# Squares ahead of a short copy, copies ahead of later squares, and three waits in the weight queue of a hybrid decoder layer

## The chip, the cores and the metric

The kernel runs on one Trainium2 chip, on all 8 of its cores at once; each core computes half of one of four sequences (1024 tokens of its own). The metric is the device time of the slowest core, in microseconds, as a median over runs. The engines of a core are named as in the profile: PE (TensorE), DVE (VectorE), ACT (ScalarE), POOL (GpSimd) and SP (SyncE), with POOLq and SPq for their queues of DMA issues.

## The reference

```python
hn = rms_norm(h, pre_norm_w)                 # h = meta tokens, then x; 2048 channels
z = hn @ w_in + b_in                         # 2048 -> 5120 columns, 40 blocks of 128
x_lru, g_lru = z[..., :1024], z[..., 1024:2048]
u_conf, g_conf = z[..., 2048:4096], z[..., 4096:]
xc = causal_depthwise_conv(x_lru, w4, b4)    # width 4
y_lru = rg_lru(xc, ...) * silu(g_lru)        # gated linear recurrence over time
y_conf = conformer_conv(u_conf, ...) * silu(g_conf)  # u*sigmoid(u), conv 31, LN, swish, 1024x1024
y = concatenate([y_lru, y_conf]) @ w_out
out = h + rms_norm(y, post_norm_w)           # rms_norm: x * rsqrt(mean(x*x) + eps) * w
```

## The kernel before

Every core holds two stretches of tokens: its **own** 1024 (8 tiles of 128) and a **prefix** of 1040 that it needs for the recurrence. The stage that the change touches brings these in. Tiles are numbered 0 to 16 in the order in which they are loaded: 0 to 5 are own tiles, 6 (`HALO`) is a short tile of the prefix's last 32 tokens, 7 and 8 are the last two own tiles, 9 to 16 are the rest of the prefix.

Each tile i passes through a chain over four engines. SP's queue loads x (`load_x(i)`, four buffers `xs`; a buffer is free once tile i-4 has been squared and scaled). ACT forms the sum of squares (`squares(i)`), DVE adds epsilon (`prep(i)`), ACT takes the root (`root(i)`), DVE takes the reciprocal and multiplies by it and by the norm's weight into one of three `hnb` buffers (`scale(i)`), PE turns the tile with 16 transposes (`transposes(i)`, line 329) into two PSUM banks, and ACT and DVE each copy one bank into `hnt` or `hntp` (`copy_t(i)` on both, ACT line 652, DVE line 896). The transposes of tile i wait for `hnb` of tile i and for both copies of the tile before.

Between the transposes PE multiplies: the columns of `u_conf` are done in this stage, j = 0 to 7, each with a block `ub(j)` and a block `ua(j)` of w_in against both halves of the own tokens (`ub(j,0)`, `ua(j,0)`, `ub(j,1)`, `ua(j,1)`) and `halo(j)` against the 32 tokens; all of these are line 338. A block of 512 columns is 16 matmuls. ACT puts a sigmoid on each ub (`sigmoid_b`, `sigmoid_h`), DVE multiplies it by ua (`glu`, `glu_h`). Own tiles are multiplied as they arrive (j = 0, 1, and the first half of j = 2); the prefix tiles are turned within j = 2 to 6, where `T_AT` says: tile 9 in j = 2, tiles 10 and 11 in j = 3 (after `ub(3,1)` and after `ua(3,1)`), 12 and 13 in j = 4, 14 and 15 in j = 5, 16 in j = 6.

Nothing reorders this at run time. Each engine has one hand-written list of instructions that it goes through in order, and an instruction whose semaphore is missing holds everything behind it on that engine. The lists of ACT and of DVE for this stage are what the change edits. The third list is that of POOL, which issues the loads of w_in's 40 blocks (`load_win(q)`, line 1213, a cast to bf16 on the way): blocks 0 to 9 have a slot each, block q from 10 on reuses the slot of an earlier block and waits until PE is through with it. Blocks 10 to 15 serve `ub`/`ua` of j = 5, 6 and 7. Semaphore `d_x[k]` counts the landings of x tiles k, k+4, k+8, ..., 16 for each.

Of the kernel before, what the change touches and what calls it, by code (L numbers as in the profile page):

```python
# [137 lines left out]
def build_program():  # L138
# [39 lines left out]
    with stack:  # L178
# [458 lines left out]
        def _(e):  # L637
            def squares(i):
                e.wait_ge(d_x[i % 4], 16 * (i // 4 + 1))
                if i > 0:  # L640
                    e.wait_ge(S.a_sq, i)
                n = rows(i)
                e.activation(out=JK[0:n, :], in_=XS[i % 4][0:n, :], func=AF.Square, accum_out=SQ[i]).then_inc(S.a_sq, 1)  # L643

            def root(i):
                e.wait_ge(S.v_sd, i + 1)
                e.activation(out=SD[i], in_=SD[i], func=AF.Sqrt).then_inc(S.a_sd, 1)

            def copy_t(i):
                e.wait_ge(S.t_tr, i + 1)  # L650
                dst, n = tr_dst(i, 0)
                e.activation(out=dst, in_=PST[TB][:, :, 0:n], func=AF.Copy).then_inc(S.a_tr, 1)  # L652
# [8 lines left out]
            def sigmoid_h(j):  # L661
                e.wait_ge(S.t_ubh, j + 1)
                if j >= 2:
                    e.wait_ge(S.v_vh, j - 1)
                e.activation(out=SG[j % 2][:, 0:32], in_=PSB[4][:, 0:32], func=AF.Sigmoid,
                             bias=vcol("b_in", 24 + j)).then_inc(S.a_ubh, 1)
# [15 lines left out]
            copy_t(5)  # L682
            root(6)
            squares(7)
            copy_t(6)
            root(7)
            sigmoid_b(2, 0)
            squares(8)
            copy_t(7)
            root(8)  # L690
            squares(9)
            copy_t(8)
            sigmoid_b(0, 1)
# [13 lines left out]
            root(12)  # L707
            for j in (3, 4):
                sigmoid_b(j, 0)
                squares(13 + 2 * (j - 3))  # L710
                sigmoid_b(j, 1)
                copy_t(10 + 2 * (j - 3))
                squares(14 + 2 * (j - 3))
                copy_t(11 + 2 * (j - 3))
                sigmoid_h(j)
                root(13 + 2 * (j - 3))
                root(14 + 2 * (j - 3))
            sigmoid_b(5, 0)
# [136 lines left out]
        def _(e):  # L855
# [22 lines left out]
            def prep(i):  # L878
                e.wait_ge(S.a_sq, i + 1)
                e.tensor_scalar(out=SD[i], in0=SQ[i], scalar1=1.0 / D, scalar2=EPS, op0=ALU.mult,  # L880
                                op1=ALU.add).then_inc(S.v_sd, 1)

            def scale(i):
                n = rows(i)
                e.wait_ge(S.a_sd, i + 1)
                e.reciprocal(out=RS[i], in_=SD[i]).then_inc(S.v_rs, 1)
                if i >= 3:
                    e.wait_ge(S.t_tr, i - 2)
                e.wait_ge(S.v_rs, i + 1)
                e.scalar_tensor_tensor(out=HNB[i % 3][0:n, :], in0=XS[i % 4][0:n, :], scalar=RS[i], in1=NPRE[0:n, :],  # L890
                                       op0=ALU.mult, op1=ALU.mult).then_inc(S.v_hb, 1)

            def copy_t(i):
                e.wait_ge(S.t_tr, i + 1)
                dst, n = tr_dst(i, 8)
                e.tensor_copy(out=dst, in_=PST[TB + 1][:, :, 0:n]).then_inc(S.v_tr, 1)
# [12 lines left out]
            def glu_h(j):  # L909
                e.wait_ge(S.t_uah, j + 1)  # L910
                e.wait_ge(S.a_ubh, j + 1)
                if j >= 3:
                    e.wait_ge(d_vd[j % 3], 16 * (j // 3))
                e.scalar_tensor_tensor(out=V[j % 3][:, :, 0:4], in0=PSB[5][:, 0:32].rearrange("p (n q) -> p q n", q=8),
                                       scalar=vcol("b_in", 16 + j),
                                       in1=SG[j % 2][:, 0:32].rearrange("p (n q) -> p q n", q=8),
                                       op0=ALU.add, op1=ALU.mult).then_inc(S.v_vh, 1)
                e.wait_ge(S.v_vh, j + 1)
                e.tensor_scalar(out=V[j % 3][:, :, 0:2], in0=V[j % 3][:, :, 0:2], scalar1=vcol("flag"), scalar2=None,
                                op0=ALU.mult).then_inc(S.v_vfix, 1)  # L920
# [13 lines left out]
                scale(i)  # L934
            glu(0, 0)
            glu(1, 0)
            for i in range(6, 9):
                prep(i)
                copy_t(i - 1)
                scale(i)  # L940
            glu(2, 0)
            copy_t(8)
            prep(9)
# [16 lines left out]
            for j in (3, 4):  # L960
                i = 13 + 2 * (j - 3)
                glu(j, 0)
                prep(i)
                copy_t(10 + 2 * (j - 3))
                glu(j, 1)
                prep(i + 1)
                copy_t(11 + 2 * (j - 3))
                glu_h(j)
                scale(i)
                scale(i + 1)  # L970
            glu(5, 0)
# [235 lines left out]
        @block.gpsimd  # L1207
        def _(e):
            def load_win(q):
                if q >= 10:  # L1210
                    sem, v = win_free(S, win_prev(q))
                    e.wait_ge(sem, v)
                e.dma_start(out=WIN[win_slot(q)], in_=win_d[WIN_COL[q]]).then_inc(d_win[win_slot(q)], 16)  # L1213

            def load_wout(cc):
                e.dma_start(out=WOUT[cc], in_=wout_d[cc * 128:(cc + 1) * 128, :]).then_inc(d_wout[cc // 4], 16)

            def cast_xc(own, j, t):
                t0, n = (OT if own else PT)[t]
                e.wait_ge(S.v_xc, chain_n(own, j, t))  # L1220
                e.tensor_copy(out=(XCBO if own else XCBP)[:, t0:t0 + n],  # L1221
                              in_=(XO if own else XP)[:, t0:t0 + n]).then_inc(S.p_xcb, 1)

            def taps(g4):
                if g4 >= 2:
                    e.wait_ge(S.t_c31, g4 - 1)
                e.dma_start(out=DG[g4 % 2], in_=taps_d[g4].rearrange("p (a b) -> p a b", b=16)).then_inc(d_dg[g4 % 2], 16)

            e.iota(iota_i, pattern=[[1, 128]], base=0, channel_multiplier=-1).then_inc(S.p_iota, 1)
            e.iota(iota_b, pattern=[[16, 8], [0, 16]], base=0, channel_multiplier=-1).then_inc(S.p_iota, 1)  # L1230
            e.wait_ge(S.d_vecs, 16)
            load_win(0)
            e.wait_ge(S.d_x0, 16)
            load_win(1)
            for q in range(2, NWIN):
                e.wait_ge(d_win[q - 2], 16)
                load_win(q)
            e.wait_ge(S.d_x0, 48)
            for q in range(NWIN, 10):
                load_win(q)  # L1240
            e.dma_start(out=wga, in_=wga_d).then_inc(S.d_wga, 16)
            e.dma_start(out=wgx, in_=wgx_d).then_inc(S.d_wgx, 16)
            e.dma_start(out=dg4, in_=dg4_d).then_inc(S.d_dg4, 16)
            for q in range(10, 22):
                if q == 19:
                    e.wait_ge(S.v_hb, 17)
                    e.wait_ge(S.a_sq, 17)
                    taps(0)
                    taps(1)
                load_win(q)  # L1250
            for j in range(8):
                if j > 0:
                    cast_xc(True, j - 1, 0)
                    cast_xc(True, j - 1, 1)
                if j < 7:
                    taps(2 * j + 2)
                load_win(23 + 2 * j)
                cast_xc(False, j, 0)
                cast_xc(False, j, 1)
                cast_xc(False, j, 2)  # L1260
                load_win(22 + 2 * j)
                if j == 2:
                    load_wout(0)
                if j < 7:
                    taps(2 * j + 3)
            e.wait_ge(S.t_xp, 24)
            for ci in range(8):
                e.dma_start(out=PW[ci], in_=pw_d[ci * 128:(ci + 1) * 128, :]).then_inc(S.d_pw, 16)

            cast_xc(True, 7, 0)  # L1270
            cast_xc(True, 7, 1)
            load_win(38)
            load_win(39)
            e.wait_ge(S.t_sq, 16)
            load_wout(1)
            e.wait_ge(S.t_cv, 40)
            load_wout(2)
            load_wout(3)
            e.wait_ge(S.t_gx, 40)
            load_wout(4)  # L1280
            e.wait_ge(S.t_gc, 6)
            load_wout(5)
            for m in range(4):
                e.wait_ge(S.t_gc, 2 * (3 + m) + 2)
                load_wout(6 + m)
                if m < 3:
                    e.wait_ge(S.t_t1, 2 * m + 2)
                    load_wout(10 + 2 * m)
                    load_wout(11 + 2 * m)
# [151 lines left out]
```

## Time and profile before

| what | value |
|---|---|
| median of 3 runs | 627.17 us (626.92 to 627.7) |
| the profiled execution | 625.91 us, of which the slowest core's span 624.4 us |
| spans of the 8 cores | 618.7 to 624.4 us |
| PE busy | 585.0 us, 94% of the span |
| DVE, ACT, POOL busy | 51%, 49%, 14% |
| chain that ended last | PE 70%, DVE 9%, ACT 8%, DMA 6%, issue 5% |
| DMA, busy share of its 16 engines | 0.9 or more in most slices from 16 us to 125 us |

The page has the busy time of every engine, the span in 40 slices with PE's granted clock, the chain of work that ended last, and the costliest groups of instructions. Times in a timeline are microseconds from the start of the core's span. Line 338 is the helper of all projections of this stage, so single steps are told apart by their place in time. The profiled execution's own time lies 1.26 us under the median of the runs.

### The profile page before, as it was taken

The numbers are of one execution on the slowest core, as the hardware profiler recorded it, in microseconds if no ns is written. First come the engines' busy times: TensorE is split into PE (matmuls) and PEld (weight loads), VectorE is DVE, ScalarE is ACT, GpSimd is POOL, SyncE is SP. The second block draws the span as 40 slices with busy tenths as digits, with TensorE's granted clock in tenths as the row PEclk, the third lists the DMA queues.
The fourth block names the chain that finished last, engine by engine and source line by source line (L and its number), as shares of the span: only waits on it lengthen the run. The fifth ranks groups of instructions, "written<-read, shape, count | busy, mean of one in ns | idle before, by whom it ended". The sixth has DMA issues, their size and how long they took to land.

```text
span 624.4 us, 11050 instructions; the slowest of 8 cores (618.7 to 624.4 us)
## 1 busy us (share of the span) xinstructions
PE 585.0 (94%) x3928; PEld 321.4 (51%) x3928; DVE 319.2 (51%) x467; ACT 305.7 (49%) x468; POOL 85.5 (14%) x129
## 2 busy tenths in 40 slices
PE   4578897999999999999999999999999999999995
PEld 1567754555555555555555555454555444444442
DVE  4256454551124293939383848478635624434443
ACT  2357674642125648484848484727995003222221
POOL 1102010000112131404131312152120000000000
PEclk9999998999999999999999999999999999999998
DMA  7999999924899453455344444259999402533352
GB/s 178 236 224 251 242 210 251 228 53 87 154 163 163 76 102 57 95 100 96 67 88 75 78 76 77 36 78 175 165 175 177 177 1 76 195 134 135 135 179 91
DMA packets 30406, 83.56 MB, mean 134 GB/s; under 512 B 11249, under 2 KB 11377, under 8 KB 26993
## 3 DMA queue, kind: packets, MB, share of 16 engines
q0 software_dynamic: 11952, 43.52, 40.7%
q1 hardware_dynamic: 18402, 39.34, 20.0%
q8 instruction: 33, 0.54, 0.4%
q14 instruction: 19, 0.16, 0.1%
HBM read 115.82 MB, written 10.55 MB: 202 GB/s over the span
## 4 chain that ended last, share of the span: by engine, by line
PE 70%; DVE 9%; ACT 8%; DMA 6%; issue 5%; DVEq 0%; POOL 0%; ACTq 0%; SPq 0%; POOLq 0%
PE ps L338 35%; PE ps L613 18%; PE ps L604 4%; PE ps L493 3%; DMA xs<-xp 3%; PE ps L466 3%; PE ps L329 2%; DVE hnb L890 2%; DMA win<-w_in_r 2%; DVE ip L1038 2%; ACT L765 1%; DVE ip L1033 1%; ACT xmp L765 1%; DVE xmp L1018 1%; ACT rp L760 1%
## 5 line engine op out<-in xcount | busy, mean ns | idle before, releaser
L338 PE MATMUL ps<-hnt,win 128*128 128x512 bf16 (+2 forms) x1488 | 263.9, 333 | 8.2 <-ACT hnt L652 3.6
L338 PEld LDWEIGHTS ps<-hnt,win 128*128 128x128 bf16 x1488 | 127.2, 99 | 120.3 <-issue 10.1
L848 ACT ACTIVATE jk<-ps 128x512 bf16<-128x512 f32 x32 | 19.1, 597 | 108.9 <-PE ps L613 108.6
L338 PE MATMUL ps<-hntp,win 128*128 128x346 bf16 (+2 forms) x576 | 66.1, 266 | 0.4 <-issue 0.3
L613 PE MATMUL ps<-wout,yl 128*128 128x512 bf16 x256 | 60.0, 379 | 0.0
L613 PE MATMUL ps<-wout,yc 128*128 128x512 bf16 x256 | 60.0, 379 | 0.0
L338 PEld LDWEIGHTS ps<-hntp,win 128*128 128x128 bf16 x576 | 42.9, 97 | 20.7 <-issue 0.6
L1213 POOL DMA_DIRECT2D win<-w_in_r x36 | 19.2, 534 | 197.6 <-PE ps L338 165.7
L643 ACT ACTIVATE jk<-xs 128x2048 bf16<-128x2048 f32 (+1 forms) x17 | 32.4, 1907 | 27.2 <-DMA xs<-xo 16.1
L1181 DVE TENSOR_TENSOR outt<-ps,npost 128x512 f32<-128x512 f32 x32 | 22.0, 689 | 44.8 <-ACT jk L848 44.7
L890 DVE SCALAR_TENSOR_TENSOR hnb<-xs,vecs,npre 128x2048 bf16<-128x2048 f32 (+1 forms) x17 | 40.0, 2351 | 1.8
L613 PEld LDWEIGHTS ps<-wout,yl 128*128 128x128 bf16 x256 | 25.1, 98 | 30.2
L613 PEld LDWEIGHTS ps<-wout,yc 128*128 128x128 bf16 x256 | 25.0, 98 | 30.2
L777 ACT ACTIVATE ccb<-c 128x512 bf16<-128x512 f32 x16 | 10.1, 632 | 55.7 <-DVE c L1068 55.7
L1221 POOL CAST xcbp<-xmp 128x346 bf16<-128x346 f32 (+1 forms) x24 | 31.0, 1293 | 27.8 <-DVE xmp L1018 27.7
L329 PE MATMUL ps<-ident,hnb 128*128 128x128 bf16 (+1 forms) x272 | 19.7, 231 | 13.1 <-DVE hnb L890 10.0
L466 PE MATMUL ps<-xl,dg__59 128*128 128x512 bf16 (+2 forms) x160 | 31.9, 338 | 0.0
L338 PE MATMUL ps<-hnt,wine 128*128 128x512 bf16 x128 | 28.9, 385 | 0.0
L903 DVE SCALAR_TENSOR_TENSOR v<-ps,vecs,sg 128x512 bf16<-128x512 f32 x16 | 11.8, 748 | 33.1 <-PE ps L338 27.1
L742 ACT ACTIVATE rp<-ps,vecs 128x346 f32<-128x346 f32 (+1 forms) x24 | 13.2, 552 | 30.4 <-DVE vecs L1047 16.1
L604 PE MATMUL ps<-st,pw 128*128 128x512 bf16 x128 | 27.8, 379 | 0.0
L329 PEld LDWEIGHTS ps<-ident,hnb 128*128 128x128 bf16 (+1 forms) x272 | 17.6, 105 | 18.0 <-issue 16.4
(125 smaller groups left out, 706.4 us busy)
## 6 DMA issues: line engine op xcount, KB each, us to landing
win<-w_in_r POOLq DMA_DIRECT2D x36, 512.0 KB, 7.8
dg<-taps POOLq DMA_DIRECT2D x16, 640.0 KB, 7.7
xs<-xo SPq DMA_DIRECT2D x8, 1024.0 KB, 12.4
xs<-xp SPq DMA_DIRECT2D x8, 1024.0 KB, 15.3
wout<-w_out POOLq DMA_DIRECT2D x16, 512.0 KB, 14.5
xe<-xo SPq DMA_DIRECT2D x8, 1024.0 KB, 5.3
out<-outt SPq DMA_DIRECT2D x32, 256.0 KB, 2.1
vd<-v SPq DMA_DIRECT2D x8, 264.0 KB, 11.8
```

Source lines behind the costliest of these rows:

```text
L329: ins = e.transpose(out=PST[TB + k // 8][:, k % 8, 0:n], in_=HNB[i % 3][0:n, k * 128:(k + 1) * 128], identity=ident[0:n, 0:n])
L338: ins = e.matmul(out, lhsT=WIN[win_slot(q)][:, k, :], rhs=rhs(k), start=(k == 0), stop=(k == KT - 1))
L466: ins = e.matmul(b[:, 0:n], lhsT=dg4[:, j * 4 + k, :], rhs=XL[j % 2][:, o + k:o + k + n], start=(k == 0), stop=(k == 3))
L493: ins = e.matmul(PSB[5][:, 128 * i:128 * i + 128], lhsT=DG[g4 % 2][:, 40 * i + 8 * m:40 * i + 8 * m + 8, :].rearrange("p a b -> p (a b)"), ...
L604: ins = e.matmul(PSB[PW_BANK[m % 8]], lhsT=PW[ci][:, co * 128:(co + 1) * 128], rhs=ST[:, ci, 4 * hh:4 * hh + 4, :].rearrange("p a b -> p ( ...
L613: return e.matmul(PSB[(i % 2) * 4 + dsl], lhsT=y[:, cc % 8, i * 128:(i + 1) * 128], rhs=WOUT[cc][:, dsl * 512:(dsl + 1) * 512], start=(cc ...
L643: e.activation(out=JK[0:n, :], in_=XS[i % 4][0:n, :], func=AF.Square, accum_out=SQ[i]).then_inc(S.a_sq, 1)
L848: e.activation(out=JK2, in_=PSB[(i % 2) * 4 + dsl], func=AF.Square, accum_out=OSQ[i][:, dsl:dsl + 1]).then_inc(S.a_osq, 1)
L890: e.scalar_tensor_tensor(out=HNB[i % 3][0:n, :], in0=XS[i % 4][0:n, :], scalar=RS[i], in1=NPRE[0:n, :], op0=ALU.mult, op1=ALU.mult).then_i ...
L1181: e.tensor_tensor(out=OUTT[i % 2][:, sl], in0=PSB[(i % 2) * 4 + dsl], in1=NPOST[:, sl], op=ALU.mult).then_inc(S.v_on, 1)
L1213: e.dma_start(out=WIN[win_slot(q)], in_=win_d[WIN_COL[q]]).then_inc(d_win[win_slot(q)], 16)
L1221: e.tensor_copy(out=(XCBO if own else XCBP)[:, t0:t0 + n], in_=(XO if own else XP)[:, t0:t0 + n]).then_inc(S.p_xcb, 1)
```

## The change

Three things are edited. **First**, around the short tile 6: ACT now does `squares(8)` and `root(7)` before the copy of tile 6, and `root(8)` right behind that copy, ahead of `sigmoid_b(2, 0)`; DVE does `prep(8)` before `scale(7)`, and `scale(7)` before the copy of tile 6. **Second**, in j = 3 and 4: ACT does the copy of tile 10 (12) before `squares(13)` (`squares(15)`), and the copy of tile 11 (13) and `sigmoid_h` before `squares(14)` (`squares(16)`); DVE's `prep`s move accordingly. **Third**, POOL waits before block 10 of w_in for x tile 12, before block 12 for x tile 13, and before block 14 for x tile 14.

```diff
@@ ACT
             squares(7)
+            squares(8)
+            root(7)
             copy_t(6)
-            root(7)
+            root(8)
             sigmoid_b(2, 0)
-            squares(8)
             copy_t(7)
-            root(8)
             squares(9)
@@ ACT
             for j in (3, 4):
                 sigmoid_b(j, 0)
-                squares(13 + 2 * (j - 3))
                 sigmoid_b(j, 1)
                 copy_t(10 + 2 * (j - 3))
-                squares(14 + 2 * (j - 3))
+                squares(13 + 2 * (j - 3))
                 copy_t(11 + 2 * (j - 3))
                 sigmoid_h(j)
+                squares(14 + 2 * (j - 3))
                 root(13 + 2 * (j - 3))
                 root(14 + 2 * (j - 3))
@@ DVE
-            for i in range(6, 9):
-                prep(i)
-                copy_t(i - 1)
-                scale(i)
+            prep(6)
+            copy_t(5)
+            scale(6)
+            prep(7)
+            prep(8)
+            scale(7)
+            copy_t(6)
+            scale(8)
+            copy_t(7)
             glu(2, 0)
@@ DVE
             for j in (3, 4):
                 i = 13 + 2 * (j - 3)
                 glu(j, 0)
-                prep(i)
                 copy_t(10 + 2 * (j - 3))
                 glu(j, 1)
-                prep(i + 1)
+                prep(i)
                 copy_t(11 + 2 * (j - 3))
                 glu_h(j)
+                prep(i + 1)
                 scale(i)
                 scale(i + 1)
@@ POOL
             for q in range(10, 22):
+                if q in (10, 12, 14):
+                    e.wait_ge(d_x[(q - 10) // 2], 64)
                 if q == 19:
```

## Rows read from the trace of the kernel before

**Rows 1.** Spans and mean granted clock of two of the 8 cores.
```profile
core 1: 624.4 us, clock 0.995
...
core 6: 623.4 us, clock 0.997
```

**Rows 2.** Waits of PE, core 1, 60 to 180 us: total, times, longest.
```profile
PE ps L329 <- ACT hntp L652: 3.1, 1, 3.1
PE ps L329 <- DVE hnb L890: 2.2, 2, 1.8
```

**Rows 3.** Timeline of PE, core 1: start, length, what, [idle before <- releaser].
```profile
63.66 1.05 PE L329 MATMUL ps<-ident,hnb 128*128 128x128 bf16 x16 [1.76 <-DVE hnb L890]
...
70.43 1.05 PE L329 MATMUL ps<-ident,hnb 128*128 128x128 bf16 x16 [0.48 <-DVE hnb L890]
...
105.51 1.67 PE L329 MATMUL ps<-ident,hnb 128*128 128x128 bf16 x16 [3.14 <-ACT hntp L652]
...
118.86 1.06 PE L329 MATMUL ps<-ident,hnb 128*128 128x128 bf16 x16
...
123.20 1.06 PE L329 MATMUL ps<-ident,hnb 128*128 128x128 bf16 x16
...
124.91 10.52 PE L338 MATMUL ps<-hnt,win 128*128 128x512 bf16 x48
```

**Rows 4.** Timeline of ACT, core 1, around the short tile and around tile 13.
```profile
55.02 1.90 ACT L643 ACTIVATE jk<-xs 128x2048 bf16<-128x2048 f32 x1
...
60.38 0.20 ACT L647 ACTIVATE vecs<-vecs 128x1 f32<-128x1 f32 x1
...
65.85 1.28 ACT L647 ACT_TABLE_LOAD   x1
...
101.77 1.91 ACT L643 ACTIVATE jk<-xs 128x2048 bf16<-128x2048 f32 x1 [5.79 <-DMA xs<-xp]
...
104.25 1.01 ACT L652 ACTIVATE hntp<-ps 128x1024 bf16<-128x1024 bf16 x1
107.81 1.91 ACT L643 ACTIVATE jk<-xs 128x2048 bf16<-128x2048 f32 x1 [2.56 <-DMA xs<-xp]
...
112.22 0.30 ACT L647 ACTIVATE vecs<-vecs 128x1 f32<-128x1 f32 x2
```

**Rows 5.** Timeline of DVE, core 1, the same two places.
```profile
60.11 0.29 DVE L896 COPY hntp<-ps 128x256 bf16<-128x256 bf16 x1 [2.23 <-PE ps L329]
...
60.94 2.35 DVE L890 SCALAR_TENSOR_TENSOR hnb<-xs,vecs,npre 128x2048 bf16<-128x2048 f32 x1
...
115.32 2.35 DVE L890 SCALAR_TENSOR_TENSOR hnb<-xs,vecs,npre 128x2048 bf16<-128x2048 f32 x1
117.59 0.74 DVE L903 SCALAR_TENSOR_TENSOR v<-ps,vecs,sg 128x512 bf16<-128x512 f32 x1
...
120.02 0.69 DVE L896 COPY hntp<-ps 128x1024 bf16<-128x1024 bf16 x1 [1.62 <-PE ps L329]
```

**Rows 6.** Granted clock of core 1 in one us (0.50, before DMA share and GB/s).
```profile
107.00:108.00 1.00, 1.00 (x35) 0.97 (x34) 0.00 (x0) 0.19 (x1) 0.00 (x0) 0.50 1.07 242
```

**Rows 7.** Timeline of PE, core 6, which kept its clock.
```profile
105.89 1.05 PE L329 MATMUL ps<-ident,hnb 128*128 128x128 bf16 x16 [2.96 <-ACT hntp L652]
117.95 1.06 PE L329 MATMUL ps<-ident,hnb 128*128 128x128 bf16 x16
```

**Rows 8.** x tiles 8, then 13 and 14, on core 1: issue, then time to landing.
```profile
L1300 SPq DMA_DIRECT2D xs<-xo x1: 328/328/328, 47.3 to 47.3; - x1
DMA to landing us min/median/max: 7.0/7.0/7.0
...
L1300 SPq DMA_DIRECT2D xs<-xp x2: 332/332/333, 84.9 to 88.0; - x2
DMA to landing us min/median/max: 16.7/18.2/19.6
```

**Rows 9.** First of six w_in blocks issued from 77.8 us: its time to landing.
```profile
DMA to landing us min/median/max: 20.3/20.3/20.3
```

## The prediction, made before the changed kernel was run

> **What bounds the kernel now.** I read the spans and clocks of the cores first, then the page's engine shares and chain, then who kept PE waiting in the stage that is edited, and only then the timelines of PE, ACT and DVE around the longest of these waits. PE is busy for 94% of the span and the chain that ended last is mostly PE, so a microsecond taken off PE's idle time early is a microsecond off the end, unless PE finds another wait later. The slowest core is core 1, and core 6 is 1.0 us behind it [rows 1]. In the stretch from 60 to 180 us PE of core 1 waits for only two things that matter: 3.1 us once for an ACT copy, and twice for DVE's scaled tile, 2.2 us together [rows 2]. I write T7 for the transposes of tile 7, and so on. The timeline puts the two waits of 1.76 and 0.48 us ahead of T7 and T8, and the 3.14 us ahead of T11 [rows 3].
>
> What holds T11 is seen on ACT: it stood 5.79 us in `squares(13)` for the landing of x tile 13, did the 1.91 us of squares, a sigmoid, and then at 104.25 the copy of tile 10, which T11 wants and which had nothing to do with tile 13 [rows 4]. That the copy's input was long there is plain from PE's list: T10 was followed by `ua(3,1)`, a third of a group of 10.5 us [rows 3], and only then did PE wait. What holds T7 is `root(7)`, at 60.38 behind the copy of the short tile, though tile 7 had been squared by about 57 [rows 4].
>
> PE paid more than the wait: after it the granted clock was 0.50 of full, its lower level of 1.2 GHz [rows 6]. From T11 to T12 core 1 took 118.86 - 105.51 = 13.35 us [rows 3], while core 6, which had waited 2.96 us and kept 2.4 GHz, took 117.95 - 105.89 = 12.06 us for the same work [rows 7]. So the clock cost core 1 another 1.29 us.
>
> **First part: T7 and T8.** Nothing is added or taken away but for the order. Tile 8 was on its way from 47.3 and landed at 54.3 [rows 8], so `squares(8)` can follow `squares(7)` at once. Squares begin at 55.02; two of them at 1.90 and some 0.2 for reading each sum out (the length of the smallest ACT instruction, 0.20) end at 59.2 [rows 4]. `root(7)` then starts at 59.25 in place of 60.38. From root to the scale was 60.94 - 60.38 = 0.56, the scale takes 2.35 [rows 4, 5]: it ends at 62.15 in place of 63.3. Now DVE's copy of the short tile, 0.29 [rows 5], comes behind it, and T7 needs that too: 62.4. From the end of a copy to PE's start is 105.51 - 105.26 = 0.25 [rows 3, 4], so T7 starts at 62.7, not at 63.66: 0.95 us less. The least and the most are 0.8 (everything a little later) and 1.15 (the scale alone decides, 0.37 behind its end as before). T8 waited 0.48 behind PE's own work. Its scale now follows the short copy, since `root(8)` is done on ACT right behind ACT's short copy: 62.4 + 0.3 + 2.35 = 65.0, while PE gets there at 70.43 - 0.48 - 0.95 = 69.0. So 0.48 goes entirely. **Sum: 1.43 us.** Two table loads of ACT (1.28 each, the one at 65.85 and the next sigmoid's [rows 4]) fall away as well, because both roots now stand ahead of the sigmoid; PE waited for neither, so I count nothing.
>
> The Trainium skill, "ScalarE: Activation LUTs", section "What ACT_TABLE_LOAD costs", puts a change of set at 2.66 us, a load of 1.283 and a drain of 1.38. Here the load took 1.28 and nothing idle stands between it and the root; by the page ACT would win 5.3 us rather than 2.6, and the time would be the same by either, as ACT isn't what PE waits for there.
>
> **Second part: T11.** Three waits to check, one for each thing T11 wants. ACT's copy of tile 10 (1.01) now follows `sigmoid_b(3,1)` and T10; PE has 3.5 us of `ua(3,1)` ahead of T11, so it is ready in time. DVE's copy (0.69) stands behind `glu(3,0)` (0.74) [rows 5]: together 1.4, ready too. Tile 11 is scaled before, as `scale(11)` and `scale(12)` are ahead of all this. So the 3.14 us go, and with a PE that doesn't stop the 1.29 of clock go with them: 4.43 on core 1, and 2.96 on core 6 [rows 2, 3, 7]. The least for the clock term is 0 (it falls elsewhere), the most 1.29.
>
> **What is late next.** `squares(13)` moves behind the copy of tile 10, and still waits for tile 13. Behind it on ACT are the copy of tile 11, `sigmoid_h(3)`, `squares(14)`, both roots. T12 wants the copy of tile 11, but PE has three blocks of work first, over 10 us [rows 3]. T13 is the tight one: it wants DVE's copy of tile 12, which stands behind `scale(13)`, `scale(14)` and `glu(4,0)`, and these behind the roots, and the roots behind `squares(14)`, so behind the landing of tile 14 at 88.0 + 19.6 = 107.6 [rows 8]. Before, squares began at 107.81 and the roots at 112.22, with a copy and a sigmoid between them [rows 4]; now only the read-out and the table load are, so the roots come at 107.81 + 1.91 + 0.2 + 1.28 = 111.2. From roots to the second scale was 115.32 - 112.22 = 3.10; then 2.35, the 0.74 of glu, the copy's 0.69 and 0.25 to PE [rows 4, 5]: 118.3, or 10.7 behind the landing. PE would be at T13 at 123.20 - 1.43 - 3.14 - 1.29 = 117.34 [rows 3]. If tile 14 lands as before, PE waits 0.95 us. But tiles 13 and 14 are issued once tiles 9 and 10 are scaled, and that hangs on PE's halo work, 1.43 us earlier: landing 106.2, T13 free at 116.9, no wait. I take none, and keep 0.95 for the range. T15 stands in the same way to tile 16, with both its ends moved alike.
>
> **Third part: POOL.** The waits hold `load_win(10)` to (15), and in POOL's list everything behind them (blocks 16 on, the conv31's taps), until tile 14 has landed, 107.6 at the latest. The blocks were issued from 77.8; the first landed 20.3 later, at 98.1 [rows 9], and is wanted at 124.9 by `ub(5,0)` [rows 3]. Even were it issued only at tile 12's landing, it has over 20 us of cover; if that cover were gone, each us of lateness would be a us of PE. Blocks 12 to 15 are wanted one and two passes of j later, some 17 us each (118.86 to 124.91 and on [rows 3]). What is behind in POOL's list waits for PE work past 140 us anyhow. So the wait costs 0. What can it give? x tile 13 took 16.7 us [rows 8] while a lone tile 8 took 7.0. But the first of the six blocks needed 20.3 us because older transfers of POOL's queue (the gates' and conv4's weights) were still ahead of it [rows 9]; that queue has work with or without block 12 until after 104 us, when tile 13 has landed. I count 0; the bound on the other side is that all x lands sooner and T13 has more room, worth at most the 0.95 that I didn't charge.
>
> The Trainium skill, "DMA: Bandwidth & Descriptors", section "Queues, rings and completion order", says that each DMA engine takes turns between the queue rows for which it has work. By that rule to hold back requests that stand behind others in their own row frees nothing for x; it speaks against this part having an effect, and the sum is the same with it.
>
> **Sum.** Core 1: 1.43 + 3.14 + 1.29 = 5.9, from 624.4 to 618.5. Core 6: 1.43 + 2.96 = 4.4, from 623.4 to 619.0 [rows 1, 2, 3, 7]. The slowest is then core 6, 5.4 us below the old slowest. Against the profiled execution that is 625.91 - 5.4 = 620.5; its median of runs lay 1.26 higher, at 627.17, so 621.8.
>
> **Rivals.** (a) The wait moves: PE, early now, stops at T13 or T15 for scales and copies behind a late x tile. For it: the room is only 0.4 us by the sum above. Against it: the landings move too. Stalls of 1 to 2.7 on the slowest cores, the clock included, leave 2.7 to 4.4: 624.5 at the low end. (b) Nothing measurable: T7 and T11 find the next requirement just as late, for example DVE's copy behind a longer list, and only what doesn't matter moves: 626.5. Against it is that each requirement above comes over 1 us early. (c) Slower: tile 14's landing slips. T13 is free 10.7 behind it, so from a landing at 112.5 on the whole 5.9 of core 1 is eaten, and at 114 it is 1.5 us slower: 628.7. It would take x to get a smaller share than the 16.7 us a tile of before; the third part works the other way, so I give it little. (d) More: x is really relieved by the held blocks and the clock never drops on any core: 620.4.
>
> **Chances.** Forecast 0.66; (a) 0.17; (b) 0.09; (c) 0.05; (d) 0.03. The bound of 0.2% is 1.25 us, about what a measurement of this kernel can tell from no change. Faster by more: forecast, (a) and (d), 0.86; within: (b), 0.09; slower: (c), 0.05. The range from 620.0 to 625.4 takes in the forecast with its bounds (0.95 and the clock's 1.29 on one side, 0.95 and 0.2 for T7 on the other), (d) and most of (a).
>
> **What would show it.** PE's timeline: the wait ahead of T7 falls from 1.76 to 0.8 and that ahead of T8 to nothing; no wait ahead of T11 and a granted clock of 1.0 behind it; T11 to T12 takes 12.06 on every core. ACT: `squares(13)` still stands for its tile, but behind the copy. If instead a wait of a microsecond shows ahead of T13 or T15, it is (a); if PE waits for a w_in block in j = 5 to 7, the third part was mis-costed. Tile 13 should land some 16 us behind its issue, as before; 10 or less would prove the third part at work. The forecast is wrong if the removed idle time turns up anywhere between 120 and 180 us.

## The result, and the profile after

| | before | after |
|---|---|---|
| median of the runs | 627.43 us (4 runs) | 619.73 us (3 of 4 runs) |
| profiled execution | 625.91 us | 619.98 us |
| slowest span of 8 cores | 624.4 us | 618.4 us |
| mean span of the 8 cores | 621.9 us | 615.3 us |

Now and then an execution runs in a slower state of the chip, one of the changed kernel's four among them (722.85 us), and the medians here leave such executions out; with it the changed kernel's would be 619.86.

The changed kernel takes 0.9867 of the time before, with a 95% interval of 0.9839 to 0.9895. Compared a second time (run e7 below), it was 0.9885 (0.9866 to 0.9905), 619.58 beside 626.83 us. So it is 7.2 to 7.7 us faster, where 5.4 was forecast, with 620.0 as the lower end of the range, missed by 0.1 to 0.4 us: the sign was right, the size too small.

Waits of PE on the slowest core, now core 3, in the stretch from 60 to 180 us (total, times, longest), which answer to [rows 2]:

```profile
PE ps L338 <- issue: 0.5, 2, 0.3
PE ps L329 <- DVE hntp L896: 0.5, 1, 0.5
```

The wait for ACT's copy is gone, and of the two waits for the scaled tile one is left, at 0.5 us, and now it is DVE's copy of the short tile that ends it. The timeline of PE on that core (start, length, what, idle before), beside [rows 3]:

```profile
61.15 0.56 PE L329 MATMUL ps<-ident,hnb 32*128 32x32 bf16 x16
...
64.09 1.05 PE L329 MATMUL ps<-ident,hnb 128*128 128x128 bf16 x16 [0.49 <-DVE hntp L896]
...
70.22 1.06 PE L329 MATMUL ps<-ident,hnb 128*128 128x128 bf16 x16
...
102.15 1.06 PE L329 MATMUL ps<-ident,hnb 128*128 128x128 bf16 x16
114.22 1.06 PE L329 MATMUL ps<-ident,hnb 128*128 128x128 bf16 x16
118.56 1.06 PE L329 MATMUL ps<-ident,hnb 128*128 128x128 bf16 x16
```

T11 (102.15) follows PE's work without a gap, and from T11 to T12 it is 114.22 - 102.15 = 12.07 us, the length at 2.4 GHz (12.06 or 12.07 on every core); the granted clock of the ten microseconds behind 100 is 1.00:

```profile
100.00:110.00 10.00, 10.00 (x88) 5.52 (x87) 2.41 (x7) 6.17 (x7) 2.11 (x4) 1.00 1.02 245
```

ACT's timeline shows both edits at work, beside [rows 4]: two squares back to back and a root behind them, and later the copy of tile 10 (98.96) ahead of the squares of tile 13 (100.11); the wait for tile 14 is still there (2.51 us) and now holds nobody up:

```profile
56.82 1.89 ACT L643 ACTIVATE jk<-xs 128x2048 bf16<-128x2048 f32 x1
...
58.90 1.91 ACT L643 ACTIVATE jk<-xs 128x2048 bf16<-128x2048 f32 x1
...
60.81 0.19 ACT L647 ACTIVATE vecs<-vecs 128x1 f32<-128x1 f32 x1
...
98.96 1.02 ACT L652 ACTIVATE hntp<-ps 128x1024 bf16<-128x1024 bf16 x1
100.11 1.91 ACT L643 ACTIVATE jk<-xs 128x2048 bf16<-128x2048 f32 x1
...
107.01 1.91 ACT L643 ACTIVATE jk<-xs 128x2048 bf16<-128x2048 f32 x1 [2.51 <-DMA xs<-xp]
```

To see where the time went I split each core's span at the starts of its transposes. Means over the 8 cores, in us, worked out from the timelines:

```
             start to T6   T6 to T8   T8 to T16   T16 to the end   span
before          57.8         11.0       80.4          472.7        621.9
after           57.9          9.1       76.9          471.5        615.3
difference       0.0         -1.9       -3.5           -1.2         -6.6
```

The profiled pair alone has less to show, 624.4 to 618.4 on the slowest core, because the slowest core of the changed kernel's execution reached T6 1.7 us later (61.15 beside 59.44), ahead of anything that the change moves; from T6 to the end it is 7.7 us shorter.

The last difference was not forecast at all. Nearly all of it has one place. In the last pass of the main loop, j = 7, POOL casts `xmp` for PE's gates while DVE runs a long scan. Before (core 1):

```profile
402.73 1.07 DVE L1018 TENSOR_SCALAR xmp<-ps,vecs 128x348 f32<-128x348 f32 x2
...
403.71 2.28 DVE L1038 TENSOR_TENSOR_SCAN ip<-rp,ip 128x1024 f32<-128x1024 f32 x1
403.75 2.94 POOL L1221 CAST xcbp<-xmp 128x348 bf16<-128x348 f32 x2 [2.87 <-DVE xmp L1018]
...
406.52 0.31 PE L476 MATMUL ps<-xcbp,wga 128*128 128x348 bf16 x1 [1.49 <-POOL xcbp L1221]
```

After (core 3; five lines were added to the file, so line 1018 is now 1023, 1038 is 1043 and 1221 is 1226):

```profile
397.67 1.07 DVE L1023 TENSOR_SCALAR xmp<-ps,vecs 128x348 f32<-128x348 f32 x2
...
398.38 2.89 POOL L1226 CAST xcbp<-xmp 128x348 bf16<-128x348 f32 x2 [2.28 <-DVE xmp L1023]
...
398.65 2.35 DVE L1043 TENSOR_TENSOR_SCAN ip<-rp,ip 128x1024 f32<-128x1024 f32 x1
...
400.09 0.31 PE L476 MATMUL ps<-xcbp,wga 128*128 128x348 bf16 x1
...
402.61 0.31 PE L476 MATMUL ps<-xcbp,wga 128*128 128x346 bf16 x1 [0.33 <-DVE xmp L1023]
```

Before, POOL began its cast 0.04 us behind the start of DVE's scan, 1.02 us behind that of DVE's evacuation, and PE waited 1.49 us for it. After, it began 0.71 us behind the evacuation and 0.27 ahead of the scan; PE had no wait for this cast and one of 0.33 for the next gate. That is 1.16 us less. The first cast alone shows it (of one line's instructions: duration in ns):

```profile
L1221 POOL CAST xcbp<-xmp x1: 2520/2520/2520, 403.7 to 403.7; 128x348 bf16<-128x348 f32 x1
```

```profile
L1226 POOL CAST xcbp<-xmp x2: 477/1439/2401, 398.4 to 398.9; 128x348 bf16<-128x348 f32 x1, 128x346 bf16<-128x346 f32 x1
```

It takes 0.48 us when it starts ahead of the scan, and 2.52 us when it starts behind it. In the changed kernel it is then the second cast that meets the scan (2.40 us); before, the second came behind it and took 0.48. PE wants the first cast sooner, so which of the two is held makes the difference. The Trainium skill, "SBUF — State Buffer", section "SBUF: two separate sides", says that VectorE and GpSimd share one pair of ports by an exclusive lock, also for a VectorE operation with two SBUF inputs against a GpSimd one that reads SBUF, and that whichever starts first holds it for the whole instruction. The trace agrees: the cast that started 0.04 us late ended at 406.27, 0.28 behind the end of the scan.

### The profile page after: what moved, and what is told of

Same layout as the page of the kernel before. It is cut to its first block, busy times and chain, and to the rows that moved or that the text cites. A ratio compares the mean times of both kernels' runs of the same rounds, so it can differ in the third digit from the quotient of the medians.

```text
span 618.4 us, 11051 instructions; the slowest of 8 cores (612.3 to 618.4 us)
## 1 busy us (share of the span) xinstructions
PE 585.1 (95%) x3928; PEld 322.5 (52%) x3928; DVE 318.5 (51%) x467; ACT 302.5 (49%) x466; POOL 85.4 (14%) x129
## 4 chain that ended last, share of the span: by engine, by line
PE 73%; DVE 8%; DMA 7%; ACT 7%; issue 4%; DVEq 0%; SPq 0%; ACTq 0%
PE ps L338 39%; PE ps L613 18%; DMA xs<-xo 7%; PE ps L604 4%; PE ps L493 3%; DVE ip L1043 3%; PE ps L466 3%; PE ps L329 2%; ACT L765 1%; DVE ip L1038 1%; DVE xmp L1023 1%; ACT xmp L765 1%; ACT rp L760 1%; PE ps L502 1%; PE ps L480 1%
## 5 line engine op out<-in xcount | busy, mean ns | idle before, releaser
L338 PEld LDWEIGHTS ps<-hnt,win 128*128 128x128 bf16 x1488 | 129.0, 100 | 122.1 <-issue 11.6
L742 ACT ACTIVATE rp<-ps,vecs 128x346 f32<-128x346 f32 (+1 forms) x24 | 13.2, 550 | 29.7 <-DVE vecs L1052 16.2
L826 ACT ACTIVATE sprime<-c,vecs 128x128 bf16<-128x128 f32 x64 | 25.5, 486 | 0.0
```

The lines of the kernel that those rows point to most:

```text
L338: ins = e.matmul(out, lhsT=WIN[win_slot(q)][:, k, :], rhs=rhs(k), start=(k == 0), stop=(k == KT - 1))
L826: e.activation(out=SP_[:, g, :], in_=C[:, g, :], func=AF.Silu, bias=vcol("lnbP", g), scale=vcol("lnwP", g)).then_inc(S.a_s, 1)
```

## The experiments

Four runs took the change apart, four followed the late 1.2 us and the second edit or repeated the whole, two asked whether more is to be had. All compute the whole layer. Ratios are to the kernel before, timed beside them on the same chip; "tail" is T16 to the end, the median over the 8 cores of the profiled execution (before: 472.67, after: 471.47).

| run | median us | ratio (95%) | T6 to T8 | wait at T11 | tail |
|---|---|---|---|---|---|
| before | 626.59 to 626.91 | | 10.99 | 2.0 to 3.3 | 472.67 |
| e1 first part | 622.14 | 0.9935 (0.9914 to 0.9956) | 9.09 | 0.3 to 2.3 | 472.31 |
| e2 second part | 622.43 | 0.9934 (0.9919 to 0.9948) | 10.99 | none | 472.68 |
| e3 third part | 625.88 | 0.9985 (0.9975 to 0.9994) | 10.99 | 0 to 3.4 | 471.77 |
| e4 first and second | 620.88 | 0.9911 (0.9891 to 0.9932) | 9.09 | none | 472.37 |
| e5 idle waits on POOL | 625.88 | 0.9989 (0.9976 to 1.0001) | 10.99 | 2.2 to 4.0 | 471.82 |
| e6 changed, ACT longer | 619.98 | 0.9886 (0.9873 to 0.9900) | 9.08 | none | 471.72 |
| e7 changed, again | 619.58 | 0.9885 (0.9866 to 0.9905) | 9.08 | none | 471.51 |
| e8 changed, j = 3 only | 619.26 | 0.9879 (0.9864 to 0.9893) | 9.09 | none | 471.48 |
| e9 changed, scan later | 620.71 | 0.9904 (0.9887 to 0.9922) | 9.08 | none | 472.45 |
| e10 changed, more hold | 619.23 | 0.9886 (0.9865 to 0.9907) | 9.08 | none | 471.58 |

The wait at T11 is the time from T10 to T11 less the 4.35 us that it takes without one (0.16 more than the idle time that a timeline lists, 3.30 for 3.14 on core 1 before). In e1 and e3 one core each lost 3 us earlier, between T8 and T9, and so waited little or nothing at T11; in e1 the loss shows as 1.62 us of "issue" in the halo blocks and slower matmuls behind.

And how long x took from issue to landing, in us, medians over the cores (tiles 13, 14, 15, 16):

```
before        16.2  19.4  17.2  24.0
e1            15.0  18.5  16.4  24.0
e2            15.9  19.2  17.2  23.4
e3            15.9  16.4  11.8  19.4
e4            15.8  18.6  16.5  24.1
e5            16.1  19.3  17.1  24.0
after         15.1  17.8  15.5  22.9
e10           12.6  12.4   7.8  16.0
```

**e1: the first part alone.**

```diff
             squares(7)
+            squares(8)
+            root(7)
             copy_t(6)
-            root(7)
+            root(8)
             sigmoid_b(2, 0)
-            squares(8)
             copy_t(7)
-            root(8)
```

(and DVE's order to match)

> First part alone (squares(8) and both roots ahead, DVE's order to match). What is open: the changed kernel won 1.9 us from T6 to T8 where 1.43 was forecast, and 1.3 us more behind T16, in the pass j = 7 of the main loop, where nothing was edited. Theory A: that late 1.3 us comes from ACT's list being two table loads shorter, so that ACT is 0.3 us earlier at j = 7 and POOL's cast gets in ahead of DVE's scan. Only the first part takes table loads away, so here T6 to T8 falls from 11.0 to 9.1, T11 still waits some 3 us, and T16 to the end is 471.4, not 472.7: 3.2 us faster. Theory B: the late 1.3 us comes with the third part (POOL's list, DMA): then T16 to the end stays 472.7 and the gain is 1.9.

T6 to T8 is 8.98 to 9.09 on the eight cores, 1.9 less, as in the changed kernel. The tail fell by 0.36, not by 1.2: Theory A is worth a third of it. At j = 7 the scan still comes first (400.78 on core 7), and PE's wait for the cast is 0.29 shorter than the 1.49 before:

```profile
400.82 2.93 POOL L1226 CAST xcbp<-xmp 128x348 bf16<-128x348 f32 x2 [2.58 <-DVE xmp L1023]
403.59 0.31 PE L476 MATMUL ps<-xcbp,wga 128*128 128x348 bf16 x1 [1.20 <-POOL xcbp L1226]
```

T11's wait is shorter than before, most cores 1.6 to 2.3. Core 7 of this run:

```profile
102.70 1.05 PE L329 MATMUL ps<-ident,hnb 128*128 128x128 bf16 x16 [1.71 <-ACT hntp L652]
...
104.42 12.09 PE L338 MATMUL ps<-hnt,wine 128*128 128x512 bf16 x48
```

The group of 48 took 12.09 where it takes 10.5 at full clock, and the granted clock (the 0.50) had fallen two microseconds behind T11:

```profile
105.00:106.00 1.00, 1.00 (x4) 0.30 (x2) 0.00 (x0) 0.26 (x1) 0.00 (x0) 0.50 1.01 299
```

So even this shorter wait of 1.7 us was followed by the lower clock. Two of 8 cores paid that here, four in the profiled execution of the kernel before (from T11 to T12 13.0 to 13.4 us on cores 1, 3, 4 and 7), six in that of e5. Tile 13 landed in 15.0 us, 1.2 less. So this part is worth some 4 us by itself, more than the 1.9 + 0.4 that its own places show: it takes some off the wait at T11 too.

**e2: the second part alone.**

```diff
                 sigmoid_b(j, 0)
-                squares(13 + 2 * (j - 3))
                 sigmoid_b(j, 1)
                 copy_t(10 + 2 * (j - 3))
-                squares(14 + 2 * (j - 3))
+                squares(13 + 2 * (j - 3))
                 copy_t(11 + 2 * (j - 3))
                 sigmoid_h(j)
+                squares(14 + 2 * (j - 3))
```

(and DVE's `prep`s to match)

> Second part alone (copies of tiles 10 and 12 ahead of the squares of 13 and 15, and so on). Expected of both theories: T6 to T8 as before (11.0), no wait ahead of T11, T10 to T11 4.35 in place of 7.5, full clock behind it: 3 to 4.4 us faster on the slowest core. T16 to the end: 472.7, as no table load goes.

As expected in each item: 4.2 us faster, T7 and T8 still wait, T11 doesn't, the tail is unchanged. Core 0, where T10 is at 99.59:

```profile
64.30 1.05 PE L329 MATMUL ps<-ident,hnb 128*128 128x128 bf16 x16 [1.76 <-DVE hnb L890]
71.07 1.05 PE L329 MATMUL ps<-ident,hnb 128*128 128x128 bf16 x16 [0.48 <-DVE hnb L890]
...
103.93 1.06 PE L329 MATMUL ps<-ident,hnb 128*128 128x128 bf16 x16
```

The two parts together (e4) are worth 5.7 us and not the 8.6 of their sum, since both draw on the wait at T11.

**e3: the third part alone.**

```diff
             for q in range(10, 22):
+                if q in (10, 12, 14):
+                    e.wait_ge(d_x[(q - 10) // 2], 64)
```

> Third part alone (three waits of POOL for x). My prediction's theory: nothing, within 0.3 us; x tile 13 still takes 16 to 17 us, T11 still waits as long. Rival: in the changed kernel tile 13 took 14.5 to 15.1 where before it took 16.7, so the waits do relieve x; with T11 waiting for tile 13 as before, a microsecond and a half sooner is 1.5 us off that wait, and more where it saves the clock. Theory B above: T16 to the end falls to 471.4 here.

It is 0.7 us faster by the medians, 0.9 by the ratio. Tile 13 took 15.9 us and T11 waited as before, so the rival falls, as far as T11 goes; but tiles 14 to 16 came 3 to 5 us sooner. The queues of the DMA engines show x's larger share: packets, MB and share of the 16 engines' time from 85 to 101 us on core 1, before and then in e3, where the software queue has POOL's loads and the hardware queue SP's.

```profile
q0 software_dynamic: 381, 1.82, 69.0%
q1 hardware_dynamic: 388, 1.67, 31.3%
...
q1 hardware_dynamic: 602, 3.46, 65.7%
q0 software_dynamic: 258, 0.92, 36.1%
```

Cores 2, 5 and 7 are alike; on cores that reach this stage later the shift comes later (core 0, 96 to 112 us: POOL's queue 57.0% before, 30.3% in e3).

And the tail is 471.77, 0.9 less: Theory B holds for the larger share of it, while it doesn't say whether the held traffic or the longer list of POOL does it.

**e4: the first and second part, without the third.** The edit is those of e1 and e2 together.

> First and second part without the third. If the third part is worth nothing in the changed kernel, as nothing waits for tiles 13 to 16 there, this is the changed kernel's time within 0.3 us, 7.5 us below the kernel before; x tile 13 takes 16 to 17 us. Rival: without the waits tiles 14 and 16 land 1 to 3 us later and T13 or T15 waits up to 1 us.

Here the rival came true, on one core. The run is slower than the changed kernel by some 1.2 us (620.88 beside 619.73 and 619.58; the intervals of the ratios overlap a little). The tail explains 0.9. The rest is near the noise; it may come from the wait I had as rival (a), which one core of this run shows and which is not shown to have cost the median anything. PE's timeline on core 7, and the landing time of x tile 16 there, issued at 94.1:

```profile
130.89 1.05 PE L329 MATMUL ps<-ident,hnb 128*128 128x128 bf16 x16 [1.06 <-DVE hntp L896]
```

```profile
DMA to landing us min/median/max: 26.5/26.5/26.5
```

T15 started 130.89 - (94.1 + 26.5) = 10.3 us behind that landing; the forecast had T13, and T15 likewise, free 10.7 behind it. In the profiled executions of the kernels that have the third part no core waited at T13 or T15.

**e5: three waits on POOL that hold nothing.**

```diff
             for q in range(10, 22):
+                if q in (10, 12, 14):
+                    e.wait_ge(d_x[0], 48)
```

> The kernel before, with three waits put into POOL's list where the third part has them, on a count that POOL has already passed, so that they hold nothing. What the first runs left open: T16 to the end fell by 0.9 us in the two kernels that have the third part (471.4 and 471.8) and not in those without (472.3 and 472.7), and at j = 7 POOL began its cast 0.72 us behind DVE's start with the third part, 1.02 without, that is just ahead of DVE's scan or just behind it. Theory: three more instructions in POOL's list move the place where it stalls for its next instructions, and that is all. Then here T16 to the end is 471.7 to 471.8, the time 0.9 us below the kernel before, and x lands as before (tile 14 in 19 to 20 us, tile 16 in 24). Rival: it's the held loads that shift the traffic: then T16 to the end stays 472.7 and the time is the kernel before's.

x lands as before, and the tail is 471.82: the theory holds. Three instructions in POOL's list, which do nothing, are worth the 0.85 us of the tail; the ratio of the whole times, 0.9989, reaches up to 1.0001 and can't show it alone. But in the profiled executions the tail parts by these three instructions whatever else was edited: 471.6 to 471.9 on the cores of e3 and e5, 472.5 to 472.8 in the kernel before and in e2; 471.3 to 471.7 in the changed kernel, 472.2 to 472.6 in e1 and e4. In POOL's timeline at j = 7 (core 1) the cast now begins 0.72 behind DVE's start at 397.90, ahead of the scan at 398.88:

```profile
398.62 2.89 POOL L1221 CAST xcbp<-xmp 128x348 bf16<-128x348 f32 x2 [2.56 <-DVE xmp L1018]
```

PE's wait of 1.49 us for the first cast becomes one of 0.61 for the next gate, 0.88 less.

In the chain of the kernel before, the piece that this removes stands right behind an "issue" of 0.38 us, time in which POOL waited for nothing that the profile shows:

```profile
402.73 0.59 DVE xmp L1018
403.32 0.02 issue
403.35 0.02 POOLq L1220
403.36 0.38 issue
403.75 2.53 POOL xcbp L1221
```

That the 0.38 us are spent fetching instructions is my reading of it; shown is that they go when the list is three instructions longer.

**e6: the changed kernel, ACT's list two instructions longer.**

```diff
             sigmoid_h(7)
+            e.activation(out=vcol("hin", 1), in_=vcol("one"), func=AF.Copy)
+            e.activation(out=vcol("hin", 2), in_=vcol("one"), func=AF.Copy)
```

> The changed kernel with two tiny instructions more on ACT at the end of the input stage, in place of the two table loads that the first part took away. The first part alone made T16 to the end 0.35 us shorter. Theory: by ACT's place in its list (a stall of 0.3 us for instructions ahead of its casts at j = 7): here T16 to the end rises from 471.4 to 471.8. Rival: it comes from the earlier table loads themselves or from DVE's order; then it stays at 471.4.

The tail is 471.72, between 471.69 and 471.88 on all cores; of the changed kernel it is 471.33 to 471.72 in two executions. The medians differ by 0.2 of the 0.36, and the cores' ranges touch. PE's wait at j = 7 is plainer: 0.62, where the changed kernel has 0.33, the same 0.29 that e1 took off. Core 2:

```profile
402.68 0.31 PE L476 MATMUL ps<-xcbp,wga 128*128 128x346 bf16 x1 [0.62 <-DVE xmp L1025]
```

So this 0.29 goes with the length of ACT's list, as the theory has it; the whole time can't show it (619.98). PE's wait at this place, in us, on all 8 cores of each kernel's profiled execution:

```
ACT's list as before    POOL's as before  1.48 to 1.50 (before, e2)
ACT's list as before    POOL's +3         0.61 to 0.62 (e3, e5)
two table loads fewer   POOL's as before  1.20 to 1.21 (e1, e4)
two table loads fewer   POOL's +3         0.33 to 0.34 (after, e7, e8, e10)
two idle ones instead   POOL's +3         0.61 to 0.62 (e6)
```

**e7: the changed kernel again.**

> The changed kernel again, beside the others on one chip. Expected 619.9, 0.989 of the kernel before, with T16 to the end at 471.4; 1 us or more below the kernel without the third part, 0.9 of it behind T16, the rest from T15, which waited 1.06 us on one core of that kernel.

It repeats: 619.58, a tail of 471.51.

**e8: the second part in j = 3 only.**

```diff
             for j in (3, 4):
                 sigmoid_b(j, 0)
+                if j == 4:
+                    squares(13 + 2 * (j - 3))
                 sigmoid_b(j, 1)
                 copy_t(10 + 2 * (j - 3))
-                squares(13 + 2 * (j - 3))
+                squares(13 if j == 3 else 16)
                 copy_t(11 + 2 * (j - 3))
                 sigmoid_h(j)
-                squares(14 + 2 * (j - 3))
+                if j == 3:
+                    squares(14 + 2 * (j - 3))
```

(ACT's list; DVE's `prep`s match)

> The changed kernel with j = 4 as it was before (squares(15) ahead of the copy of tile 12), j = 3 as changed. If only the wait at T11 was worth moving, this is the changed kernel's time within 0.3 us: tile 15 lands by 106 to 113 and the copy of tile 12 behind it is done 1 us or more ahead of T13. Rival: with PE 6 us earlier than before, T13 now waits for that copy as T11 did: a wait of 1 to 2 us at T13 on the cores whose x is late, and a time that much longer.

No wait at T13 on any core, and 619.26: the j = 4 half of the edit is worth nothing that these runs can show.

**e9: DVE's scan one place later.**

```diff
-                if j > 0:
-                    scan_p(j - 1)
                 evac_xc(False, j, 2)
+                if j > 0:
+                    scan_p(j - 1)
```

> The changed kernel with DVE's long scan of the prefix (scan_p) one place later in the main loop, behind evac_xc of the third stretch, so that POOL's first two casts of a pass no longer meet the scan. Theory: a cast of 348 columns that meets the scan waits for its end (the second cast of a pass ends with it, and at j = 7 of the kernel before the first one too, 2.53 us in place of some 0.6); then here both are short, PE's wait of 0.33 us for the second cast, 7 times, 2.3 us in all, goes, and so does all sensitivity to where POOL stalls: 1 to 2.3 us faster than the changed kernel. Rival: casts are slow for a reason of their own, then nothing changes there; or the scan comes 1.5 us later and the gates of the own tokens (a wait of 0.43 us for ACT in each pass) move with it, which gives back 1.5 us a pass: 10 us slower.

The scan no longer meets the first two casts, yet the tail is 1 us longer. The waits of PE from 170 to 430 us say why. The changed kernel (e7), then e9:

```profile
PE ps L480 <- ACT ro L742: 2.6, 6, 0.4
PE ps L476 <- DVE xmp L1023: 2.3, 7, 0.3
```

```profile
PE ps L480 <- ACT rp L742: 5.9, 7, 0.8
PE ps L480 <- ACT ro L742: 1.2, 6, 0.2
```

The 2.3 us for the evacuation and cast went as the theory has it; ACT's gates of the prefix, which can't overwrite `rp` until the scan has read it, now come later and cost 5.9. The rival had the right kind of loss, in another tile and far smaller than its 10 us.

**e10: POOL's waits one tile of x later.**

```diff
                 if q in (10, 12, 14):
-                    e.wait_ge(d_x[(q - 10) // 2], 64)
+                    e.wait_ge(d_x[(q - 8) // 2], 64)
```

> The changed kernel with each of POOL's three waits one tile of x later (13, 14, 15 in place of 12, 13, 14). The waits took x tiles 14 to 16 from 19.4, 17.2 and 24.0 us to 17.8, 15.5 and 22.9, and 13 hardly. Theory: the relief comes from w_in blocks that aren't yet in the DMA queues; then tile 13, too, lands in 13 us or less here, the six blocks land up to 15 us later, none of them after PE wants it, and the time stays the changed kernel's within 0.3 us, as nothing waits for x there. Rival: w_in is late: a wait of PE for a block at j = 5, some us longer.

All four tiles land sooner, tile 13 in 12.6 us and tile 15 in 7.8. Core 6, tile 15:

```profile
L1307 SPq DMA_DIRECT2D xs<-xp x1: 328/328/328, 95.6 to 95.6; - x1
...
DMA to landing us min/median/max: 7.3/7.3/7.3
```

That is the 7.0 of a lone tile 8 in [rows 8], and it isn't because POOL had issued nothing: four of the six blocks were issued while this tile travelled. POOL's timeline, and the queues' packets, MB and share from 95.6 to 102.9 us:

```profile
96.23 1.06 POOL L1218 DMA_DIRECT2D win<-w_in_r  x2 [37.12 <-DMA xs<-xp]
99.07 1.05 POOL L1218 DMA_DIRECT2D win<-w_in_r  x2 [1.78 <-DMA xs<-xp]
...
q1 hardware_dynamic: 318, 1.83, 81.9%
q0 software_dynamic: 52, 0.21, 16.7%
```

POOL's queue took 16.7% of the engines' time there; over tile 15's travel on core 1 before it was 55.1%. Other cores were less relieved, tile 15 took up to 12.5 us. And tile 13 took 12.6 with none of the six blocks issued, so POOL's older loads slow x as well (its queue took 57.6% from 84 to 95.7 us on core 6). The first block landed at 107.7, where it was 98.1 before on core 1, and none came too late. The time is the changed kernel's: nothing waits for x here, so it isn't a better version. Neither it nor e8 can be told from the changed kernel, and no run beats it clearly.

## Why the prediction was wrong, step by step

- **What holds T7, T8 and T11** was read right. Each wait went with the edit that was aimed at it (e1, e2).
- **"T7 starts at 62.7 ... 0.95 us less"** was short: T6 to T7 fell from 4.21 to 2.95, by 1.26. The squares and their read-outs overlap by 0.1 each, so that the root began 3.99 us behind the first squares (60.81 - 56.82), not 4.23; and PE started 0.17 us behind the copy's end (64.09 - 63.92), not 0.25. T7 to T8 gave 0.64 where 0.48 was counted, the 0.16 by which a wait costs more than its listed idle time. Together 1.9 in place of 1.43.
- **"PE waited for neither, so I count nothing"** of the two table loads missed what a shorter list does later: the tail fell from 472.67 to 472.31 (e1), and 0.29 of it comes back with two idle instructions (e6). The shortest T8 to T9 fell too, from 15.36 (before, e2, e3, e5) to 15.10 to 15.13 in the runs with the first part. The difference sits in the 64 short matmuls of the halo blocks, where no wait is recorded, and its cause stays open. 0.6 us in all.
- **The second part** gave what was forecast: the wait and, where it had been paid, the clock. The 0.16 us that a wait costs beyond its listed idle time came on top at T11. The core that would end last was chosen by one execution: core 6, which happened to keep its clock. In the profiled executions of before, e3 and e5 the slowest core is one that paid (T11 to T12 13.35, 13.23 and 13.38 us), so what the slowest core wins may be nearer to core 1's 5.9 than to 5.4; three executions don't settle it.
- **"What is late next"**: T13 and T15 had the tightness that was worked out. It is real without the third part (e4, 1.06 us on one core) and never seen with it.
- **"So the wait costs 0. What can it give? ... I count 0"** is the step that failed most. The third part gave 0.9 us through POOL's place in its list (e3, e5), far from where it stands. It also brought x tiles 14 to 16 1.1 to 1.7 us sooner in the changed kernel, which may be what keeps T15 from waiting. Tile 13 did come 1.1 us sooner (15.1 beside 16.2), but not by these waits: e3 leaves it at 15.9, e1 alone has 15.0.
- **"That queue has work with or without block 12"** was right only in part. In e3 POOL's queue moved 0.92 MB from 85 to 101 us where it had moved 1.82, and x was relieved. The rule of the Trainium skill ("DMA: Bandwidth & Descriptors", "Queues, rings and completion order"), that each DMA engine takes turns between the rows for which it has work, was drawn on against such an effect. No run here shows how an engine chooses between rows; what failed is what was put under it, that the row would be as full without the blocks.
- **The range** had no room where the time fell. Its 0.95 us on the faster side stood for a wait at T13 that the sum had never charged, so it couldn't be won; that left 0.2 for T7, and nothing for a gain outside the stage.

Summed over the terms: 1.9 for 1.43, 0.16 at T11, 0.25 for T8 to T9, 0.36 and 0.85 for the tail, against none; these make up 2.1 us that the forecast hadn't. With 5.4 that is 7.5, beside the 7.2 and 7.7 measured. So the waits and the clock were read right, and the forecast missed by terms that it put at nothing and by T7's, which it put too low.

## What to carry to other kernels

A copy that frees a buffer for the bottleneck engine belongs ahead of work that waits for a transfer, and it costs nothing to look, in each engine's list, for what stands behind such a wait. A change to an engine's list also shifts everything that this engine does later against its neighbours: compare the two traces stage by stage, also where nothing was edited, and try a few idle instructions before crediting the edit. Where executions differ by which core pays for a wait with its clock, forecast the slowest core from several executions, not from one.

## What the runs showed of the hardware that I had not expected

- A wait of 1.7 us was enough to be followed by the lower clock on one core, while core 6 before kept its clock behind 2.96 us [rows 7] and core 1 of e5 behind 3.07: the same kind of wait costs 0 or 1.0 to 1.6 us more, by core and execution.
- A GpSimd cast of 0.48 us takes 2.52 when it starts 0.04 us behind a VectorE scan, and not when it starts 0.27 ahead. 0.3 us of POOL's delay thus cost PE 0.88 us (1.49 to 0.61, e5).
- Three instructions on GpSimd that do nothing made a kernel of 627 us about 0.85 us faster in its profile (its tail on all 8 cores), where its total time shows 0.9989 (0.9976 to 1.0001).
- An x tile of 1 MB landed in 16 to 24 us while POOL's queue took over half of the DMA engines' time, and in 7.3 us (e10, tile 15 on core 6) while that queue took 16.7% with four blocks just issued: what POOL's queue moves at the time counted, not whether loads had been issued.
